# A two-layer mixed network on one core: 80 slots per expert in the second layer, modulation rows two pieces later in the queue, squares summed by TensorE

## The chip, the cores and the metric

The kernel runs on one core of one Trainium2 chip. A core has four engines that work side by side and meet only at semaphores: TensorE (PE; its weight loads are shown apart as PEld), VectorE (DVE), ScalarE (ACT) and GpSimd (POOL). A fifth, SyncE (SP), issues most of the transfers. The metric is the device time of one execution in microseconds (us), the median of three runs. All data are float32, and the trace shows each float32 matmul of the program as two records.

## The reference, cut to what matters

256 context tokens and 256 latent tokens of width 1024 go through two layers. The second layer gives only the latent tokens back.

```python
for l in range(2):
    sh1, sc1, ga1, sh2, sc2, ga2 = split(silu(c) @ mod_w[l] + mod_b[l], 6)     # and the same of c_ctx
    h = rmsnorm(x, norm1_g[l]) * (1 + sc1) + sh1
    z = h @ w_in[l]                                       # one wide product, cut into branches
    y_a, y_b, y_c = gmlp(z), attention(z), rwkv_scan(z)   # chunked MLP, latent attention, two recurrences
    x = x + ga1 * ((g_a*(y_a@w_up_a) + g_b*(y_b@w_up_b) + g_c*(y_c@w_up_c)) @ w_o[l])    # g = sigmoid(gates of z)
    h2 = rmsnorm(x, norm2_g[l]) * (1 + sc2) + sh2
    x = x + ga2 * moe(h2)
return rmsnorm(x, final_g)

def moe(t):                    # 16 experts; each token takes 2 of them, both out of one group of 4
    for e in range(16):
        out += comb[:, e] * ((silu(t @ w1[e]) * (t @ w3[e])) @ w2[e])    # 1024 -> 512 -> 1024
def rmsnorm(x, g):
    return x * rsqrt(mean(x * x) + 1e-6) * g
```

With the inputs of `setup_inputs()` the routing of the reference, worked through, gives the experts of the first layer (512 tokens) at most 103 tokens, and those of the second layer (256 tokens) these numbers: 24 23 74 57 42 22 29 27 11 14 22 13 45 37 55 17.

## The kernel before, in words

The activations `x` and `h` lie in SBUF with the features on the partitions: 8 tiles (`KT`) of 128 x 512 tokens. Each engine has its program written out by hand in the order in which it runs; nothing is moved by a scheduler. Waits are on semaphores that `OUT` counts up and `GOT` waits for.

**Weights of a layer.** `stream` lists the pieces (512 KB each, some 256 KB) in the order of use. SP issues them in that order into a ring of 4 buffers (`ring`, line 469), and each waits until TensorE is done with the piece four before it (`chunk_used`, line 465). In the merge of a layer there are 8 rounds of 5 pieces (three `gate`, two `up`), then 8 pieces `wo`. In a round TensorE makes three gate products (line 567), then three products of the branches (line 975); VectorE multiplies and adds them into `mg` (lines 1929 and 1932) once both are there.

**Modulation rows.** The merge of the first layer also computes what the modulation of both layers still lacks: 80 rows of 512 KB (`mrow`). SP loads them into 4 buffers of `mring` (line 457), between the pieces: ahead of piece number `c` of the merge it issues all rows below `rows_by(c)`, which is 80 (c - 2) / 37 rounded down, some 2.16 a piece. A row waits until VectorE has used the row four before it (`mod_row_used`). VectorE works a row off in two reductions (line 1542); ahead of the sums of round j it takes all rows below `rows_by(5j + 4)`. SP is one queue in order: while it waits for a row's buffer, the pieces behind it are not issued either.

**Experts.** The router names the tokens of each expert in slots, `CAPS[l]` to a pass: 104 in the first layer and 96 in the second. An expert over its slots makes the program run a further pass over all 16 experts with their weights loaded again (`passes`). For each expert GpSimd gathers the tokens' rows from DRAM (line 2245); TensorE turns them (`turn_x`, line 1067), makes the 1024 hidden values (`up`, line 1079: 64 columns of weights at a time, the slots stream through) and the result (`down`, line 1091: the slots are the weights, 512 columns of `w2` stream through). Weights are in two buffers: SP issues 4 MB for the next expert but one at the end of `up` (line 505), 2 MB at the end of `down` (line 508), then the store of the result (line 516). The results are gathered per token and multiplied by their weights (line 1124), and VectorE adds them to `x` (line 2112).

**The norm behind a layer.** ScalarE squares the eight tiles of `x` one by one, VectorE adds the squares into one tile (`add_square`, line 1509) between its own additions to `x`, and TensorE sums that tile over the partitions with one matmul by a matrix of ones (line 563). ScalarE takes the root, VectorE the reciprocal (line 1514) and the products with `x`; then TensorE starts the next layer (line 634).

## Time and profile before

| | us |
|---|---|
| median of 3 runs (lowest, highest) | 2261.72 (2258.09, 2267.73) |
| profiled execution, its own time | 2267.92 |
| span of its trace | 2266.1 |
| PE busy in the span | 2129.6 (94%) |
| PEld, DVE, ACT, POOL busy | 1481.8, 888.2, 489.1, 159.2 |
| merge of the first layer (583 to 867 in the trace), PE busy in it | 284, 264.1 |
| experts of the first layer (960 to 1295), PE busy | 335, 329.4 |
| experts of the second layer (1935.7 to 2235), PE busy | 299.3, 298.5 |
| from there to the end, PE busy | 31.1, 10.5 |

Times of the trace count from its first instruction. A row of a timeline gives the start, the time to the end of the last record of the group, the engine, the line, what is written and read, the number of records, and in brackets how long the engine was idle before it and what ended the idle time. Records of TensorE overlap (the next starts before the last has drained), so what one costs in a dense stretch is read from start to start.

### The profile page before, as it was taken

To read this page: it belongs to the slowest core of one execution; us is meant where nothing else is said; L and a number is where in the kernel's file an instruction comes from. 1 tells how busy PE (TensorE), PEld (TensorE's weight loads), DVE (VectorE), ACT (ScalarE), POOL (GpSimd) and SP (SyncE) were. 2 spreads that over 40 slices of the span, in tenths; PEclk is the share of its full clock that TensorE was granted. 3 is DMA by queue.
4 is the path that set the end of the run, shared out by engine and by line. 5 is a ranking of instruction groups with operands and counts; after the bars stand their busy time and mean duration, and the time that the engine had idled before them with its cause. 6 is when DMAs were issued, how large, how long until landed. Compare 5 with 4: busy or idle time off the path is not lost.

```text
span 2266.1 us, 56923 instructions
## 1 busy us (share of the span) xinstructions
PE 2129.6 (94%) x25890; PEld 1481.8 (65%) x25890; DVE 888.2 (39%) x1777; ACT 489.1 (22%) x938; POOL 159.2 (7%) x208
## 2 busy tenths in 40 slices
PE   6999999999899999799999889999999998899996
PEld 1449998445444344477777635999846887677774
DVE  3476565343287884400000248665443113100002
ACT  3313232143300002111111132332234002111111
POOL 0002133000000000110000100111200000100000
PEclk7999999999899999899999989999999999899998
DMA  7110001169466775479999321000222466699992
GB/s 264 65 38 4 4 4 46 50 223 398 163 246 221 273 281 198 154 276 366 364 370 379 114 70 55 4 4 4 72 78 73 138 227 233 251 377 381 386 380 71
DMA packets 78071, 413.90 MB, mean 183 GB/s; under 512 B 8384, under 2 KB 9600, under 8 KB 69440
## 3 DMA queue, kind: packets, MB, share of 16 engines
q1 hardware_dynamic: 52352, 334.66, 40.4%
q10 hardware_dynamic: 19328, 57.10, 6.5%
q0 software_dynamic: 6208, 19.41, 2.6%
q8 instruction: 151, 2.47, 0.4%
q14 instruction: 32, 0.26, 0.0%
HBM read 359.72 MB, written 51.42 MB: 181 GB/s over the span
## 4 chain that ended last, share of the span: by engine, by line
PE 87%; DVE 6%; DMA 3%; issue 2%; ACT 1%; POOL 0%; ACTq 0%; SPq 0%; DVEq 0%; POOLq 0%
PE ps L567 23%; PE ps L659 17%; PE ps L1079 16%; PE ps L1091 10%; PE ps L975 5%; PE ps L926 2%; PE ps L916 2%; PE ps L880 2%; PE ps L1067 1%; DMA ring<-in_gate 1%; PE ps L839 1%; PE ps L634 1%; PE ps L904 1%; PE ps L891 1%; PE ps L610 1%
## 5 line engine op out<-in xcount | busy, mean ns | idle before, releaser
L567 PE MATMUL ps<-h,ring 128*128 128x512 f32 (+1 forms) x1408 | 513.4, 523 | 17.4 <-DMA ring<-in_gate 17.4
L567 PEld LDWEIGHTS ps<-h,ring 128*128 128x128 f32 x1408 | 268.6, 192 | 252.4 <-issue 217.0
L1079 PEld LDWEIGHTS ps<-h,arena 128*64 128x64 f32 x8192 | 356.8, 138 | 26.9 <-issue 26.7
L1079 PE MATMUL ps<-h,arena 128*64 128x104 f32 (+1 forms) x8192 | 363.3, 251 | 2.5 <-ACT h L1147 2.0
L1091 PE MATMUL ps<-arena,y 128*104 128x512 f32 (+1 forms) x512 | 227.5, 597 | 1.5 <-DVE y L2096 1.5
L1147 ACT ACTIVATE arena<-ps 128x256 f32<-128x256 f32 (+4 forms) x196 | 108.4, 556 | 533.2 <-PE ps L567 411.4
L1147 ACT ACTIVATE y<-ps 128x512 f32<-128x512 f32 (+5 forms) x184 | 93.8, 510 | 505.2 <-PE ps L659 208.3
L1542 DVE CUSTOM_DVE_ANT_0 arena<-arena 128x1024 f32<-128x1024 f32 x160 | 184.0, 1220 | 0.0
L1091 PEld LDWEIGHTS ps<-arena,y 128*104 128x104 f32 (+1 forms) x512 | 82.6, 166 | 122.6 <-issue 117.7
L659 PE MATMUL ps<-y 64*64 64x64 f32 x4032 | 158.4, 220 | 0.1
L2096 DVE TENSOR_TENSOR y<-ps,y 128x416 f32<-128x416 f32 (+1 forms) x32 | 18.4, 575 | 351.1 <-PE ps L1079 351.1
L659 PEld LDWEIGHTS ps<-y 64*64 64x64 f32 x4032 | 141.5, 136 | 1.2 <-DVE y L1750 0.2
L975 PE MATMUL ps<-y,ring 128*128 128x512 f32 (+1 forms) x384 | 131.5, 500 | 5.3 <-DVE y L1915 5.3
L2245 POOL DMA_INDIRECT h<-h_rows,chosen x32 | 30.8, 961 | 1368.6 <-DVE rt L2074 584.9
L975 PEld LDWEIGHTS ps<-y,ring 128*128 128x128 f32 x384 | 75.0, 196 | 58.8 <-issue 46.7
L2099 DVE COPY rep<-ps 104x512 f32<-104x512 f32 (+1 forms) x32 | 22.0, 689 | 232.1 <-PE ps L1091 232.1
L659 PE MATMUL ps<-arena 64*64 64x64 f32 x2816 | 102.8, 219 | 3.9 <-DVE arena L1744 2.9
L1147 ACT ACTIVATE rep<-ps 128x512 f32<-128x512 f32 (+2 forms) x70 | 41.8, 597 | 260.2 <-PE ps L1091 212.5
L659 PEld LDWEIGHTS ps<-arena 64*64 64x64 f32 x2816 | 93.5, 135 | 5.8 <-issue 5.7
L567 PE MATMUL ps<-arena,ring 128*128 128x512 f32 (+1 forms) x256 | 85.9, 490 | 0.4 <-DVE arena L1932 0.4
L659 PE MATMUL ps<-arena,y 64*64 64x64 f32 x1552 | 79.2, 218 | 2.0 <-issue 2.0
L1929 DVE TENSOR_TENSOR arena<-ps,arena 128x512 f32<-128x512 f32 (+1 forms) x48 | 23.8, 550 | 141.9 <-PE ps L975 141.9
(274 smaller groups left out, 2298.6 us busy)
## 6 DMA issues: line engine op xcount, KB each, us to landing
arena<-in_w SPq DMA_DIRECT2D x30, 4096.0 KB, 15.2
arena<-in_w SPq DMA_DIRECT2D x28, 2048.0 KB, 12.6
arena<-in_mrow SPq DMA_DIRECT2D x80, 512.0 KB, 4.8
y_rows<-zeros ACTq DMA_DIRECT2D x1, 33280.0 KB, 95.8
ring<-in_gate SPq DMA_DIRECT2D x48, 512.0 KB, 4.5
ring<-in_zc SPq DMA_DIRECT2D x30, 512.0 KB, 3.3
ring<-in_mod SPq DMA_DIRECT2D x16, 512.0 KB, 5.4
ring<-in_up SPq DMA_DIRECT2D x16, 512.0 KB, 5.5
```

Source lines behind the costliest of these rows:

```text
L567: mm = pe.matmul(dst, wt[:, k * P:(k + 1) * P], rhs[:, k, t0:TOK], start=(k == 0), stop=(k == n - 1))
L659: mm = pe.matmul(ps[k, 4 * d + 2 * pair + f // 2, a:a + n * CH], lhs(k, f), rhs(k, f), start=(i == 0), stop=(i == len(terms) - 1))
L880: mm = pe.matmul(ps[:, n % 2 * 2 + q, 0:nk * P], qt[0:QK, hh, tt:tt + P], kt_[0:QK, hh, 0:nk * P], start=True, stop=True)
L916: mm = pe.matmul(ps[:, 7, t0:], wt[:, k * P:(k + 1) * P], h[:, k, t0:], start=(k == 0), stop=(k == KT - 1))
L926: mm = pe.matmul(ps[:, 7, :], h[:, 2 * i + k, t * P:(t + 1) * P], wt[:, k * 512:(k + 1) * 512], start=(i == 0 and k == 0), stop=(i == 3 an ...
L975: mm = pe.matmul(ps[:, 3 + g, t0:TOK], wt[:, at_ + k * P:at_ + (k + 1) * P], y[:, 4 * g + k, t0:TOK], start=(k == 0), stop=(k == 3))
L1079: mm = pe.matmul(ps[j * CH:(j + 1) * CH, b // 4, b % 4 * cap:(b % 4 + 1) * cap], w13[:, u, k, a:a + CH], xt_[u][:, k * cap:(k + 1) * cap], ...
L1091: mm = pe.matmul(ps[0:cap, 4 + q, :], het[u][:, k * cap:(k + 1) * cap], w2[:, u, k, q * 512:(q + 1) * 512], start=(k == 0), stop=(k == 3))
L1147: return act.activation(o, i, f, **kw)
L1542: V.tensor_tensor_reduce(mprod[:, s, :], mring[:, row % 4, :], crow[:, s, :], 1.0, 0.0, ALU.mult, ALU.add, dst[:, s:s + 1]).then_inc(*OUT( ...
L1929: TT(s_ if g else o, ps[:, 3 + g, t0:], s_, ALU.mult).then_inc(*OUT("merged", l, j, g))
L2245: pool.indirect_dma_start(xin[u][0:cap, :], None, h_rows, bass.IndirectOffsetOnAxis(chosen[0:cap, e:e + 1], 0)).then_inc(S(f"xin_in{u}"), 16)
```

## The change

Three edits. `CAPS` becomes (104, 80). SP asks `rows_by` for two pieces earlier, so that each row stands two pieces later in its queue, and goes on issuing rows ahead of the first `wo` pieces. In the norm behind a layer (`l` of 1 and 2) each square goes to its own of three buffers, TensorE multiplies every one of the eight by the matrix of ones and adds them up in bank 0, and VectorE's additions of squares are gone; the norm at the start of the first layer stays as it was.

```diff
--- before.py
+++ after.py
@@ -42,7 +42,7 @@
 PAIRS = NE // 2
 RING = 4
 SLOT = 1024
-CAPS = (104, 96)
+CAPS = (104, 80)
 MAX_PASSES = 5
 SLOTS = 520
 MOD_ROWS = 16 + 16 + 48
@@ -125,7 +125,7 @@
     "products_of_step": "p_gram p_toks p_n2 p_n4 p_x2 p_n8 p_x4 p_x8 p_h p_z p_h2 p_z1 p_u p_s",
     "products_of_inputs": "rows_turned logits v_turned kk_summed",
     "products_of_attention": "q_made k_made v_made scores prob_turned attended zb_summed v_made_raw",
-    "products_of_rest": "norm_summed read mixed routed mod_turned row_turned placed combined bias_summed offset_summed listed",
+    "products_of_rest": "norm_part norm_summed read mixed routed mod_turned row_turned placed combined bias_summed offset_summed listed",
     "step_kept_by_act": "toks_kept n2_kept n4_kept n8_kept h_kept h2_kept",
     "step_decays_by_act": "decay_in decay_out decay_end",
     "attention_by_act": "kr_spread zb_kept zb_squared zb_rooted q_kept k_kept v_stored prob pt_kept yb_kept",
@@ -449,8 +449,9 @@
 
                         sp.wait_ge(*GOT("yb_kept", 0, len(attention_pairs(0)) - 1))
                         sp.dma_start(crow, w["crow"]).then_inc(*OUT("crow_in", by=16))
-                    if l == 0 and key[0] in ("gate", "up"):
-                        while row < rows_by(5 * key[2] + (key[3] if key[0] == "gate" else 3 + key[3])):
+                    if l == 0 and key[0] in ("gate", "up", "wo"):
+                        at = 5 * key[2] + (key[3] if key[0] == "gate" else 3 + key[3]) if key[0] != "wo" else 5 * KT + key[2]
+                        while row < min(rows_by(at - 2), MOD_ROWS):
                             if row >= 4:
 
                                 sp.wait_ge(*GOT("mod_row_used", row - 4, 1))
@@ -559,8 +560,14 @@
             def norm(l):
 
                 t0 = CTX if l == DEPTH else 0
-                pe.wait_ge(*GOT("sq_added", l, 0, KT - 1))
-                pe.matmul(ps[:, 7, t0:], C(C_ONE), squares[0][:, 2, t0:], start=True, stop=True).then_inc(*OUT("norm_summed", l, 0))
+                if l == 0:
+                    pe.wait_ge(*GOT("sq_added", l, 0, KT - 1))
+                    pe.matmul(ps[:, 7, :], C(C_ONE), squares[0][:, 2, :], start=True, stop=True).then_inc(*OUT("norm_summed", l, 0))
+                    return
+                for k in range(KT):
+                    pe.wait_ge(*GOT("squared", l, 0, k))
+                    pe.matmul(ps[:, 0, t0:], C(C_ONE), squares[0][:, k % 3, t0:], start=(k == 0), stop=(k == KT - 1)) \
+                        .then_inc(*(OUT("norm_part", l, k) if k < KT - 1 else OUT("norm_summed", l, 0)))
 
             def full(dst, wt, rhs, n, t0):
                 for k in range(n):
@@ -1148,6 +1155,11 @@
 
             def square(l, which, k):
                 t0 = 0 if l < DEPTH and which == 0 else CTX if l == DEPTH else t0_of(l)
+                if l and which == 0:
+                    if k >= 3:
+                        act.wait_ge(*GOT("norm_part", l, k - 3))
+                    A_(squares[0][:, k % 3, t0:], x[:, k, t0:], ACT.Square).then_inc(*OUT("squared", l, 0, k))
+                    return
                 if k >= 3:
                     act.wait_ge(*GOT("sq_added", l, which, k - 2))
                 A_(squares[which][:, k % 2 if k else 2, t0:], x[:, k, t0:], ACT.Square).then_inc(*OUT("squared", l, which, k))
@@ -1156,7 +1168,7 @@
                 t0 = CTX if l == DEPTH else 0
                 act.wait_ge(*GOT("norm_summed", l, 0))
                 act.wait_ge(*GOT("eps_set"))
-                A_(rt[:, t0:], ps[:, 7, t0:], ACT.Sqrt, bias=eps[:, 0:1], scale=1.0 / D).then_inc(*OUT("norm_rooted", l, 0))
+                A_(rt[:, t0:], ps[:, 0 if l else 7, t0:], ACT.Sqrt, bias=eps[:, 0:1], scale=1.0 / D).then_inc(*OUT("norm_rooted", l, 0))
 
             def norm(l):
                 act.wait_ge(*GOT("mod_step", l, 0))
@@ -2113,9 +2125,6 @@
                                                in1=x[:, d, r], op0=ALU.mult, op1=ALU.add) \
                             .then_inc(*OUT(f"x_added{l}", *final_add(l, n)))
                         n += 1
-                        if s == 1 and d >= 2:
-                            add_square(l + 1, 0, d - 1)
-                add_square(l + 1, 0, KT - 1)
 
             V.memset(eps[:, 0:1], EPS).then_inc(*OUT("eps_half"))
             V.memset(eps[:, 1:2], GN_EPS).then_inc(*OUT("eps_set"))
```

**SP, merge of the first layer, around the pieces of round 3.** Names: `arena<-in_mrow` are modulation rows, `ring<-in_gate` and `ring<-in_up` the pieces of weights. Before, from the last gate piece of round 2 to the second gate piece of round 3:

```order
L469 DMA ring<-in_gate 128x1024 [waits chunk_used]
L457 DMA arena<-in_mrow 128x1024 [waits mod_row_used] x2
L469 DMA ring<-in_up 128x1024 [waits chunk_used]
L457 DMA arena<-in_mrow 128x1024 [waits mod_row_used] x2
L469 DMA ring<-in_up 128x512 [waits chunk_used]
L457 DMA arena<-in_mrow 128x1024 [waits mod_row_used] x3
L469 DMA ring<-in_gate 128x1024 [waits chunk_used]
L457 DMA arena<-in_mrow 128x1024 [waits mod_row_used] x2
L469 DMA ring<-in_gate 128x1024 [waits chunk_used]
```

The same stretch of the change:

```order
L470 DMA ring<-in_gate 128x1024 [waits chunk_used]
L458 DMA arena<-in_mrow 128x1024 [waits mod_row_used] x2
L470 DMA ring<-in_up 128x1024 [waits chunk_used]
L458 DMA arena<-in_mrow 128x1024 [waits mod_row_used] x2
L470 DMA ring<-in_up 128x512 [waits chunk_used]
L458 DMA arena<-in_mrow 128x1024 [waits mod_row_used] x2
L470 DMA ring<-in_gate 128x1024 [waits chunk_used]
L458 DMA arena<-in_mrow 128x1024 [waits mod_row_used] x2
L470 DMA ring<-in_gate 128x1024 [waits chunk_used]
```

The rows ahead of the last piece shown are those up to number 29 before and up to number 24 in the change: the same pieces, with five rows fewer in front of them.

**VectorE, end of the first layer.** `x<-ps,mod,x` adds the experts' result to `x` (16 halves of a tile), `rep<-rep` adds a square. Before:

```order
L2112 SCALAR_TENSOR_TENSOR x<-ps,mod,x 128x256 [waits products_of_rest] x11
L1509 TENSOR_TENSOR rep<-rep 128x512 [waits inputs_by_act]
L2112 SCALAR_TENSOR_TENSOR x<-ps,mod,x 128x256 [waits products_of_rest]
L1509 TENSOR_TENSOR rep<-rep 128x512 [waits readout_by_dve,inputs_by_act]
L2112 SCALAR_TENSOR_TENSOR x<-ps,mod,x 128x256 [waits products_of_rest]
L1509 TENSOR_TENSOR rep<-rep 128x512 [waits readout_by_dve,inputs_by_act]
```

The change, the whole of it up to the modulation of the next layer:

```order
L2124 SCALAR_TENSOR_TENSOR x<-ps,mod,x 128x256 [waits products_of_rest] x16
L1573 TENSOR_TENSOR mod<-mod_next,vec 128x96 [waits x_added0,param_in]
L1541 SCALAR_TENSOR_TENSOR gain<-mod,vec 128x16 [waits inputs_by_dve]
L1541 SCALAR_TENSOR_TENSOR gain<-mod,vec 128x16
L1585 TENSOR_SCALAR mu<-vec 128x15
```

Seven additions of squares have left VectorE here, and nothing is between its additions to `x`.

**TensorE, the same place.** `ps<-lora,arena` is the last product of the experts, `ps<-rep,con` the sum over the partitions, `ps<-con,y` and `ps<-h,ring` the start of the next layer. Before:

```order
L1124 MATMUL ps<-lora,arena 128x128 [waits picked_in031]
L1124 MATMUL ps<-lora,arena 128x128 x7
L563 MATMUL ps<-rep,con 128x512 [waits readout_by_dve]
L625 MATMUL ps<-con,y 128x32 [waits inputs_by_dve,param_in]
L634 MATMUL ps<-h,ring 128x512 [waits inputs_by_act,slot3]
```

The change:

```order
L1131 MATMUL ps<-lora,arena 128x128 [waits picked_in031]
L1131 MATMUL ps<-lora,arena 128x128 x7
L569 MATMUL ps<-rep,con 128x512 [waits inputs_by_act] x8
L632 MATMUL ps<-con,y 128x32 [waits inputs_by_dve,param_in]
L641 MATMUL ps<-h,ring 128x512 [waits inputs_by_act,slot3]
```

One matmul that waits for VectorE has become eight, each of which waits for a square of ScalarE. At the end of the second layer it is the same with 256 columns.

## Rows read from the trace of the kernel before

**Rows 1.** Page, part 4: the chain that ended last, by engine.

```profile
PE 87%; DVE 6%; DMA 3%; issue 2%; ACT 1%; POOL 0%; ACTq 0%; SPq 0%; DVEq 0%; POOLq 0%
```

**Rows 2.** Timeline of PE, merge of the first layer, rounds 2 to 3.

```profile
664.19 20.76 PE L567 MATMUL ps<-h,ring 128*128 128x512 f32 x48
...
695.09 7.03 PE L567 MATMUL ps<-h,ring 128*128 128x512 f32 x16
705.96 16.65 PE L567 MATMUL ps<-h,ring 128*128 128x512 f32 x32 [3.84 <-DMA ring<-in_gate]
```

**Rows 3.** Waits, 600 to 880 us: who for whom, total us, times, longest.

```profile
PE ps L567 <- DMA ring<-in_gate: 10.4, 4, 3.8
```

**Rows 4.** Timeline of SP's queue, the same place.

```profile
690.67 10.60 SPq L457 DMA_DIRECT2D arena<-in_mrow  x2
701.32 0.43 SPq L469 DMA_DIRECT2D ring<-in_gate  x1
```

**Rows 5.** Timeline of DVE, the same place.

```profile
695.29 1.89 DVE L1929 TENSOR_TENSOR arena<-ps,arena 128x512 f32<-128x512 f32 x3 [4.65 <-PE ps L975]
```

**Rows 6.** Line 1542: duration in ns, lowest, median, highest; first and last start.

```profile
L1542 DVE CUSTOM_DVE_ANT_0 arena<-arena x160: 1216/1221/1226, 619.7 to 863.2; 128x1024 f32<-128x1024 f32 x160
```

**Rows 7.** Page, part 6: DMA issues, count, KB each, us to landing.

```profile
arena<-in_mrow SPq DMA_DIRECT2D x80, 512.0 KB, 4.8
```

**Rows 8.** Timeline of PE: one `up` of the first layer, one expert of the second.

```profile
1043.69 11.63 PE L1079 MATMUL ps<-h,arena 128*64 128x104 f32 x256
...
2160.72 10.78 PE L1079 MATMUL ps<-h,arena 128*64 128x96 f32 x256
2171.44 0.88 PE L1067 MATMUL ps<-con,h 96*128 96x96 f32 x8
2172.24 7.11 PE L1091 MATMUL ps<-arena,y 128*96 128x512 f32 x16
2179.27 10.78 PE L1079 MATMUL ps<-h,arena 128*64 128x96 f32 x256
```

**Rows 9.** Timeline of PE, recurrence of the first layer: 64 weight columns, 64 streamed.

```profile
310.05 1.10 PE L659 MATMUL ps<-arena 64*64 64x64 f32 x32
310.98 1.10 PE L659 MATMUL ps<-y 64*64 64x64 f32 x32
```

**Rows 10.** Windows in the experts: length, busy us by engine, granted clock, DMA share, GB/s.

```profile
1004.80:1160.40 155.60, 155.60 (x2243) 118.52 (x2243) 10.27 (x16) 20.97 (x28) 7.83 (x8) 1.00 0.99 367
2049.43:2123.60 74.17, 74.17 (x1121) 55.26 (x1120) 4.98 (x8) 10.15 (x14) 3.67 (x4) 1.00 1.01 383
```

**Rows 11.** DMA issues, 1993 to 2197 us: count, KB each, us to landing.

```profile
arena<-in_w SPq DMA_DIRECT2D x11, 4096.0 KB, 15.4
```

**Rows 12.** Timeline of all engines, end of the first layer.

```profile
1289.22 5.62 PE L1124 MATMUL ps<-lora,arena 128*128 128x128 f32 x48 [0.40 <-DMA arena<-y_rows,index]
1289.97 3.23 DVE L2112 SCALAR_TENSOR_TENSOR x<-ps,mod,x 128x256 f32<-128x256 f32 x8 [12.18 <-PE ps L1124]
...
1301.16 1.28 ACT L1147 ACT_TABLE_LOAD   x1
...
1301.92 2.07 PE L563 MATMUL ps<-rep,con 128*128 128x512 f32 x2 [7.08 <-DVE rep L1509]
...
1304.04 0.69 ACT L1147 ACTIVATE rt<-ps,eps 128x512 f32<-128x512 f32 x1 [1.60 <-PE ps L563]
...
1310.17 9.75 PE L634 MATMUL ps<-h,ring 128*128 128x512 f32 x16 [5.93 <-ACT h L1147]
```

**Rows 13.** Window in the sum over the partitions (columns as in rows 10).

```profile
1302.00:1303.00 1.00, 1.00 (x2) 0.42 (x2) 0.01 (x1) 0.44 (x1) 0.00 (x0) 0.50 0.45 65
```

**Rows 14.** Timeline, end of the second layer.

```profile
2243.89 5.46 PE L1124 MATMUL ps<-lora,arena 128*128 128x128 f32 x32 [4.26 <-DMA arena<-y_rows,index]
...
2255.33 0.47 ACT L1147 ACTIVATE rt<-ps,eps 128x256 f32<-128x256 f32 x1 [0.45 <-PE ps L563]
```

**Rows 15.** Timeline of PE, products with 256 columns.

```profile
1907.56 3.70 PE L567 MATMUL ps<-arena,ring 128*128 128x256 f32 x16
```

## The prediction

> **What bounds the kernel now.** I read the chain of waits first: 87% of what ended last is TensorE [rows 1], and DVE has 6%. So only what shortens TensorE's own work, or an idle stretch of it, shortens the kernel. Next the timeline of PE in the three places of the change. In the merge of the first layer a round takes 30.9 us (664.19 to 695.09), and in the next one TensorE stands for 3.84 us until a gate piece lands [rows 2]; over the merge such waits make 10.4 us in 4 stretches [rows 3]. In the experts there is no gap: one expert of the second layer takes 18.55 us (2160.72 to 2179.27), of which `up` has 10.72, the turn 0.80 and `down` 7.03, from start to start [rows 8]. Between the last product of a layer (end 1294.84) and the root (1304.04) TensorE has one sum to make and waits 7.08 us for VectorE's additions [rows 12].
>
> **The modulation rows.** In round 3 SP sat from 690.67 to 701.3 on two modulation rows, and the gate piece behind them left at 701.32 [rows 4], some 4 us before TensorE got it at 705.96. VectorE had used up its rows of the round at 690.6 and waited 4.65 us for the end of round 2 [rows 5]; it frees no buffer until its sums and the first row of the next round are done. The rule is readable in the code: VectorE stops at row `rows_by(5j + 4)`, four more fit into the buffers, and before the change the second gate piece of the next round stands behind `rows_by(5j + 6)`, that is 4 or 5 rows more. Where it is 5 it blocks (30 against 25 + 4 in round 3, 41 against 36 + 4 in round 4: the two long waits); where it is 4, the third gate piece blocks. Two pieces later the second gate piece stands behind `rows_by(5j + 4)` and the third behind 2 rows more, so neither can block. The first that can is the next `up` piece, which TensorE wants 20.6 us after the round begins, while SP is free some 6 us after it (sums, one row [rows 5, 6]): 10 us to spare after landing. What could be late instead are the rows: the last of round j leave after the second gate piece of round j is used, 13.7 us into the round. But a row must wait for its buffer anyway; the ninth is free at 3.4 + 5 x 2.29 = 14.9 us, so it leaves about when it did, and lands in 4.8 us [rows 7], 2 us before VectorE wants it. VectorE needs 11 rows x 2 x 1.145 = 25.2 us (1.22 each, overlapping [rows 6]) and 3.3 for its sums (they begin at 695.3 and the second row leaves by 701.3, less 2.3 for a row and 0.4 of SP) in a round of 30.9, so it keeps 2.4 us. Taken: -10.4. Bounds: -5 if half of the waits come back as waits for `up` pieces or rows, -11.5 if a few short waits of weight loads go too.
>
> **80 slots.** `up` makes 256 records an expert. With 104 slots one takes 45.3 ns, with 96 slots 42.0, so (11.63 - 10.78) / 256 = 3.3 ns for 8 slots [rows 8], which is 2 cycles a slot at 2.4 GHz with two column halves side by side. 16 slots less are 6.7 ns a record, 1.71 us an expert, 27.3 for sixteen. The line needs that the weight loads do not bind at 35.4 ns a record. The nearest row is a stream of 64 columns with loads of 64 columns, at (310.98 - 310.05) / 32 = 29 ns [rows 9], though with 64 partitions. I take the line. The Trainium skill (TensorE: Matmul & The Clock Gate, LDWEIGHTS) puts a load at its columns over 1.2 GHz, 53 ns for 64 columns; as a floor of each record it would forbid any gain, and rows 8 and 9 are below it already, so loads must run side by side and I leave the sum as it is. `down` streams 512 columns whatever the slots: 0. The turn loads 128 columns for 96 streamed, 0.80 us; it may lose up to 0.05, taken 0. VectorE's product and ScalarE's copies get a sixth shorter under TensorE's work: 0. The router gets two instructions of one column on VectorE ahead of `passes`; TensorE waits longer for the first gathered rows: 0. What decides the number of passes: the fullest expert of the second layer has 74 tokens, under 80, so it stays at one.
>
> New period 18.55 - 1.71 = 16.84 us. Is the next expert's weight there? In a period the queue moves 6.29 MB of weights, and gather and store of 0.33 MB each (80 rows of 4 KB), together 6.95 against 7.08 MB. In the experts the DMA share is 1.01 at 383 GB/s [rows 10]. If that is the limit, a period of transfers takes 6.95 / 0.383 = 18.1 us and falls back 1.3 us each time. There is a reserve: a 4 MB load lands 15.4 us after its issue [rows 11] and is wanted 2 x 16.84 - 9.1 = 24.6 us after it, 9.2 us later. Thirteen periods lie between the first and the last load: 13 x 1.3 - 9.2 = 7.7 us of waits late in the stage. Against a limit speaks that the first layer shows a share of 0.99 at only 367 GB/s and a longer period [rows 10]; the share then says little, and the wait can be 0. I take 3. The Trainium skill (DMA: Bandwidth & Descriptors, Where 436 GB/s comes from) sets the ceiling of the 16 engines at 435 GB/s; by it 6.95 MB take 16.0 us, no load is late, and the sum is 3 us lower. Taken for this part: -27.3 + 3 = -24.3; bounds -28 and -19.6, and 0 to -5 if the weight loads bind.
>
> **Squares by TensorE.** First layer: TensorE ends the experts at 1294.84 [rows 12]. VectorE's additions to `x` run 0.40 us apart [rows 12] once the squares are gone and end near 1297, ScalarE's squares are 0.52 apart. TensorE needs two records of 512 columns for each, 0.43 us apiece (20.6 / 48 [rows 2]), so 8 x 0.86 = 6.9 us from 1294.9: 1301.9, and is the slowest of the three. The table load of 1.28 us for the root [rows 12] starts after the last square, near 1299.9, and is hidden. The root starts at 1302.0 instead of 1304.04: -2.0. The next layer's parameters, for which SP waits for the last addition, leave earlier too. Second layer, 256 columns: a record is 0.22 us (3.5 / 16 [rows 15]), 16 of them 3.5 us from 2249.35 [rows 14]: 2252.9. Here the table load decides: last square near 2251.8, load to 2253.1, root at 2253.2 instead of 2255.33: -2.1. Both rest on the full clock. Before, the sum was made at a granted clock of 0.50, the lower of the two levels, 1.2 GHz, after 7 us of idle [rows 13]; now the squares follow the products without a gap. If the clock fell all the same, 512 columns would take 8 x 1.71 = 13.7 us and the root would be 4.5 us late. On the other side `norm` and the first 9.75 us of the next layer [rows 12] would gain up to 2.7 if the clock stayed up to there (16 records at 0.43 are 6.9). Taken together: -4.1, bounds +4 and -7.
>
> **Sum.** -10.4 - 24.3 - 4.1 = -38.8 us. The profiled execution took 2267.9 (span 2266.1), which gives 2229.1. It was 6.2 above the median of the runs, 2261.7, so the median comes to 2222.9, I say 2223.
>
> **Rivals.**
> 1. The transfers bind in the second layer's experts. For it: rows 10. Against it: the reserve, and that no load is waited for now. With 7.7 us of waits, and the last load earlier by its missing gather, 2228; a queue that gets slower when it is fuller, with a period of 18.5 as now, gives 13 x 1.7 - 9.2 = 13 us, so 2233. Chance 0.25.
> 2. No transfer is late: 2220, with the clock held through the norm 2217. For it the 367 GB/s at the same share. Chance 0.3.
> 3. Weight loads bind `up` at the 42 ns of now. For it: 64-column loads over 128 partitions are shown at no shorter stream than 96. Against it: the exact line from 104 to 96, and rows 9. The 27.3 are gone, and so is the wait: 2247. Chance 0.04.
> 4. The waits of the merge move instead of going: SP stands on the same rows ahead of an `up` piece, or VectorE comes too late with its sums. For it: VectorE is busy 28.5 of 30.9 us. Then -5 instead of -10.4: 2228. Chance 0.1.
> 5. The other side: a second pass of the experts in the second layer. Its place is `passes`, its price 16 x 16.84 us and the first loads, some 285 us: about 2510, slower than before. It decides from the 81st token of one expert; the fullest has 74, so 7 tokens would have to be routed otherwise. Chance 0.01.
>
> **How the numbers follow.** The forecast (a small wait, the line in slots, the merge cleared) has 0.3, and with the rivals that makes 1. All of them but the fifth lie below 2250. About 0.5% (11 us) is what a measurement of this kernel can tell from no change; a gain under 11 us would need the third case and half of another. Faster by over 0.5%: 0.95, within: 0.03, slower: 0.02. The range goes from 2213 (all gains at their upper bounds: -11.5 - 28 - 7, with 2 us for the runs) to 2235 (the full wait of the first rival).
>
> **What would show it.** In the merge: rounds of 30.9 us throughout, no wait for gate pieces after the first, SP's long stay now ahead of `up` pieces. In the second layer's experts: `up` at 9.0 to 9.1 us and a period of 16.8 us; landing times of the 4 MB load that grow from expert to expert if the transfers bind, and waits on L1086 (`up`) late in the stage. At the layers' ends: eight pairs of records right behind the last product, 0.86 us apart, at clock 1.00. Wrong: a period above 17.5 us from the first expert on, records of 42 ns, a squares' stretch of 14 us, or more than 16 experts.

## The result, and the profile after

The changed kernel takes 2208.89 us (median of 4 runs, 2203.23 to 2213.69) against 2262.22 us of the kernel before on the same chip (4 runs): a ratio of 0.9762, 95% interval 0.9724 to 0.9799. It is 53 us faster. The forecast was 39 us faster, 2223, with a range from 2213 to 2235, so the time lies 14 us below the forecast and 4 below the range. The profiled execution took 2213.69 us (span 2211.9), the one before 2267.92, which makes 54.2 from profile to profile.

The chain of waits, which [rows 1] gives for before, in the profile after:

```profile
PE 90%; DVE 5%; DMA 2%; issue 1%; ACT 1%; POOL 0%; ACTq 0%; DVEq 0%; SPq 0%; POOLq 0%
```

TensorE ends last even more than it did. Where the 54.2 us went, read from the starts of TensorE's groups in both traces:

| stage | before | after | difference | forecast |
|---|---|---|---|---|
| start to the first gate product of the merge | 589.5 | 588.9 | -0.6 | 0 |
| merge of layer one, to the product behind its last round | 277.1 | 258.7 | -18.4 | -10.4 |
| to the experts of layer one | 96.6 | 96.5 | -0.1 | 0 |
| experts of layer one | 314.7 | 315.8 | +1.1 | 0 |
| end of layer one, to the next layer's first product | 32.3 | 29.8 | -2.5 | -2.0 |
| layer two up to its experts | 625.6 | 621.2 | -4.4 | 0 |
| experts of layer two | 300.1 | 272.5 | -27.6 | -27.3, +3 for a stall |
| end of layer two | 30.3 | 28.7 | -1.6 | -2.1 |

**Merge.** Timeline of PE in the changed kernel, the rounds that answer to [rows 2]:

```profile
662.16 20.76 PE L574 MATMUL ps<-h,ring 128*128 128x512 f32 x48
682.76 10.46 PE L982 MATMUL ps<-y,ring 128*128 128x512 f32 x24
693.06 20.76 PE L574 MATMUL ps<-h,ring 128*128 128x512 f32 x48
```

The second gate product follows the first without a gap, and seven rounds take 30.90 us each. SP's queue in the same place:

```profile
690.19 9.05 SPq L458 DMA_DIRECT2D arena<-in_mrow  x2
699.28 0.43 SPq L470 DMA_DIRECT2D ring<-in_up  x1
```

SP still stands 9 us on two rows, as in [rows 4], but what is behind them now is an `up` piece. The clock in 2 us of each kernel, granted as a share of the full 2.4 GHz (columns: length; busy us of PE, PEld, DVE, ACT, POOL; granted clock, DMA share, GB/s), first before, then after:

```profile
706.00:708.00 2.00, 2.00 (x3) 0.97 (x4) 2.00 (x5) 0.00 (x0) 0.00 (x0) 0.50 0.73 225
```

```profile
706.00:708.00 2.00, 2.00 (x6) 0.88 (x5) 2.00 (x5) 0.60 (x1) 0.00 (x0) 1.00 1.03 352
```

Before, the records behind the wait of 3.84 us ran at the lower level (0.50, 1.2 GHz), 3 in 2 us instead of 6. This is in no term of the forecast.

**Experts.** Timeline of PE, one expert of the second layer after, for [rows 8]:

```profile
2030.60 9.07 PE L1086 MATMUL ps<-h,arena 128*64 128x80 f32 x256
2039.61 0.77 PE L1074 MATMUL ps<-con,h 80*128 80x80 f32 x8
2040.34 7.09 PE L1098 MATMUL ps<-arena,y 128*80 128x512 f32 x16
2047.36 9.07 PE L1086 MATMUL ps<-h,arena 128*64 128x80 f32 x256
```

`up` takes 9.01 us from start to start, 35.2 ns a record, and the period is 16.76. No transfer is waited for. Landing times of the 4 MB load from 1918 to 2140 us (us from issue to landing), and two windows:

```profile
DMA to landing us min/median/max: 15.8/18.9/21.6
...
1963.55:2030.60 67.05, 67.05 (x1121) 47.38 (x1121) 4.72 (x8) 9.50 (x14) 3.60 (x4) 1.00 1.01 395
2047.36:2114.42 67.06, 67.06 (x1123) 47.39 (x1122) 4.72 (x8) 9.50 (x14) 3.60 (x4) 1.00 1.00 406
```

The landings rise almost expert by expert, from 15.8 us at the first load to 21.6 at the thirteenth, 0.48 us an expert, where they stayed near 15.4 before [rows 11]. So transfers need about 16.76 + 0.48 = 17.2 us an expert in this execution, not the 18.1 of the forecast, and the reserve of 9 us outlasts the stage. A share of 1.00 to 1.01 goes with 383 GB/s in [rows 10] and with 395 and 406 here.

**Ends of the layers.** Timeline of PE and ACT, end of the first layer after, for [rows 12], then the window of the squares:

```profile
1276.28 7.13 PE L569 MATMUL ps<-rep,con 128*128 128x512 f32 x16
...
1281.59 1.28 ACT L1154 ACT_TABLE_LOAD   x1
...
1283.45 0.69 ACT L1154 ACTIVATE rt<-ps,eps 128x512 f32<-128x512 f32 x1 [0.59 <-PE ps L569]
...
1289.59 9.68 PE L641 MATMUL ps<-h,ring 128*128 128x512 f32 x16 [6.00 <-ACT h L1154]
...
1277.00:1283.00 6.00, 6.00 (x15) 2.48 (x14) 1.99 (x9) 4.70 (x7) 0.00 (x0) 1.00 0.37 103
```

The squares stand right behind the last product, at full clock; the root comes 7.1 us after the end of that product at 1276.38 (forecast 7.2, before 9.2). The first products of the next layer still take 9.68 us. At the end of the second layer the table load decides, as forecast:

```profile
2196.93 3.62 PE L569 MATMUL ps<-rep,con 128*128 128x256 f32 x16
...
2199.79 1.28 ACT L1154 ACT_TABLE_LOAD   x1
2201.08 0.47 ACT L1154 ACTIVATE rt<-ps,eps 128x256 f32<-128x256 f32 x1
```

### The profile page after: what moved, and what is told of

Its sections match the earlier page's. It is cut to its first block, busy times and chain, and to the rows that moved or that the text cites. A ratio compares the mean times of both kernels' runs of the same rounds, so it can differ in the third digit from the quotient of the medians.

```text
span 2211.9 us, 56955 instructions
## 1 busy us (share of the span) xinstructions
PE 2099.7 (95%) x25918; PEld 1452.8 (66%) x25918; DVE 880.4 (40%) x1765; ACT 486.2 (22%) x938; POOL 158.7 (7%) x208
## 4 chain that ended last, share of the span: by engine, by line
PE 90%; DVE 5%; DMA 2%; issue 1%; ACT 1%; POOL 0%; ACTq 0%; DVEq 0%; SPq 0%; POOLq 0%
PE ps L574 25%; PE ps L666 18%; PE ps L1086 15%; PE ps L1098 10%; PE ps L982 6%; PE ps L933 2%; PE ps L923 2%; PE ps L887 2%; PE ps L1074 1%; PE ps L846 1%; PE ps L641 1%; PE ps L911 1%; PE ps L898 1%; PE ps L617 1%; PE ps L867 1%
## 5 line engine op out<-in xcount | busy, mean ns | idle before, releaser
L574 PE MATMUL ps<-h,ring 128*128 128x512 f32 (+1 forms) x1408 | 507.3, 518 | 7.0 <-DMA ring<-in_gate 7.0
L574 PEld LDWEIGHTS ps<-h,ring 128*128 128x128 f32 x1408 | 267.1, 191 | 237.3 <-issue 216.3
L1086 PEld LDWEIGHTS ps<-h,arena 128*64 128x64 f32 x8192 | 331.2, 139 | 27.7 <-issue 27.7
L1086 PE MATMUL ps<-h,arena 128*64 128x104 f32 (+1 forms) x8192 | 337.3, 245 | 3.2 <-ACT h L1154 1.9
L1154 ACT ACTIVATE rep<-ps 128x512 f32<-128x512 f32 (+2 forms) x70 | 41.7, 596 | 261.1 <-PE ps L1098 213.7
```

The costliest lines, as they stand in the source:

```text
L574: mm = pe.matmul(dst, wt[:, k * P:(k + 1) * P], rhs[:, k, t0:TOK], start=(k == 0), stop=(k == n - 1))
L1086: mm = pe.matmul(ps[j * CH:(j + 1) * CH, b // 4, b % 4 * cap:(b % 4 + 1) * cap], w13[:, u, k, a:a + CH], xt_[u][:, k * cap:(k + 1) * cap], ...
L1154: return act.activation(o, i, f, **kw)
```

## Experiments

All ratios are against the kernel before on the same chip, with their 95% interval. Each kernel was profiled in one execution.

### Each part alone

Only `CAPS = (104, 80)`:

> The kernel before with 80 slots in the second layer and nothing else. Theory (no load is waited for, though the transfers set the pace and the landings grow): the stage of the experts goes from 300.1 to about 272.5 us, period 16.8 us, the 4 MB load lands 15.8 us after its issue at the first expert and 20 to 22 us at the last ones; the whole kernel 27 us less. Rival (my prediction's: the stall of transfers comes, and the full change hid it by other means): 20 to 24 us less, with waits on the up products late in the stage. The merge keeps its waits of about 10 us.

Measured: 2236.65 us, 0.9876 (0.9856 to 0.9895), 27 to 28 us less. The load lands 14.9 to 18.7 us after its issue, earlier than I wrote, and nothing waits for one. The rival, a stall hidden by something else, falls. Two readings don't fit what I wrote. The stage takes 276.8 us and not 272.5: the profiled execution was the slowest of the four (2243.60), and TensorE stops in it for 2.8 and 1.4 us without waiting for data (more on such stops below). And the landings stop growing near 18 us although the transfers and the period of 16.76 are those of the changed kernel. So 17.2 us of transfers an expert is the figure of one execution.

Only the rows two pieces later:

> The kernel before with the modulation rows two pieces later in SP's queue and nothing else. Theory (waits plus clock): the seven rounds of the first layer's merge take 30.9 us each, 216.3 instead of 233.3 us, so 17 us less to the first wo piece: 11.0 of waits and 6 to 7 of products that ran at half the clock behind a wait. Rival (my prediction's step): only the waits, 10.4 us less. A third possibility is that 17 came by chance in the one profile: then the rounds here differ from 30.9.

Measured: 2247.22 us, 0.9923 (0.9905 to 0.9940), 16 to 17 us less. Its rounds, timeline of PE:

```profile
664.12 20.76 PE L568 MATMUL ps<-h,ring 128*128 128x512 f32 x48
684.73 10.46 PE L976 MATMUL ps<-y,ring 128*128 128x512 f32 x24
695.02 20.76 PE L568 MATMUL ps<-h,ring 128*128 128x512 f32 x48
```

30.9 us again. The 17 are the edit's, and the 10.4 of the forecast lie outside the interval (13.6 to 21.5 us).

Only the squares by TensorE, and the same kernel a second time:

> The kernel before with the sums of squares by TensorE and nothing else. Theory: the first layer's end 2.5 us shorter, the second layer's 1.6 us shorter, together 4 us less (2258 against 2262). Rival: the 3.7 us that the second layer's recurrence lost in the full change belong to this edit too, by the earlier parameters of the next layer: then 8 us less, and the recurrence takes 195.6 us here instead of 199.3.

> The kernel with only the squares by TensorE once more, to tell its 8 us from chance. Theory (stage by stage the edit gives 2.1 at the first layer's end, 2.0 at the second's and at most 1 behind the first; the rest of the 8 us lay in the recurrences and the merge ahead, where the program is the same): the ratio falls between 0.9970 and 0.9985, about 4 to 6 us. Rival (the edit is worth 8 by something in the second layer): the ratio is 0.996 again and the second layer's recurrence takes 226 us or less.

Measured: 0.9962 (0.9947 to 0.9976) and 0.9965 (0.9952 to 0.9978), 8 to 9 us both times, so my 4 us are too few. The ends give 2.2 to 2.5 us and 1.9 to 2.0 us in these two profiles. The second layer's recurrence, on which the rival rests, took 226.3 and 227.0 us, counted from the first turned input (`turn_v`) to the last turned result; two profiles can't settle that. Over all profiles of this study the stages look like this (mean, lowest, highest):

| us | 12 profiles with the edit | 7 without |
|---|---|---|
| recurrence of layer one (nothing differs) | 261.1 (260.0 to 262.8) | 261.3 (260.3 to 262.7) |
| end of layer one to the recurrence of layer two | 129.7 (129.4 to 130.5) | 132.4 (131.7 to 133.0) |
| recurrence of layer two | 225.8 (225.2 to 227.0) | 227.7 (225.1 to 230.1) |

From the last product of the experts to the next layer's first one it is 15.3 us in all seven and 13.2 in all twelve. With 1.9 at the second end this places 2.7 + 1.9 + 1.9 = 6.5 of the 8 to 9 us; for the rest I can name no stage. So the rival has something: behind the edit the second recurrence was never among the long ones. Half of it can be read from the traces (below, the stops of TensorE).

The three parts alone add to 16 to 17, 27 to 28 and 8 to 9: 51 to 54, the whole of the result. Within that margin they don't depend on each other.

The kernel before itself:

> The kernel before itself, for a second profile of it. The two recurrences took 262.7 and 229.1 us in its first profile, 260.0 to 262.4 and 225.0 to 230.1 in the profiles of ten other kernels in which nothing there differs. If that is chance, this profile has other lengths than the first in them, by up to 5 us in all; if it belongs to the kernel before, the same.

Measured: 2259.59 us; recurrences 262.0 and 226.0 us. So the same kernel has 3.1 us less in its second recurrence than in its first profile, nearly the 3.7 by which the changed kernel was ahead there.

### The stops of TensorE

A place where the recurrence loses time in the first profile, timeline of PE and a window; then the same place in the second profile of before and in the profile after:

```profile
1601.34 0.27 PE L659 MATMUL ps<-arena,y 64*64 64x64 f32 x2 [1.98 <-issue]
...
1600.00:1610.00 10.00, 8.62 (x231) 8.51 (x232) 3.21 (x8) 1.96 (x4) 1.21 (x2) 0.83 0.06 20
...
1595.11 0.27 PE L659 MATMUL ps<-arena,y 64*64 64x64 f32 x2 [1.72 <-issue]
...
1578.10 0.21 PE L666 MATMUL ps<-arena,y 64*64 64x64 f32 x1 [1.01 <-issue]
```

No semaphore is waited for there. But the DMA queue that the page calls "instruction" has a packet at the same moment; from 1598 to 1600 us in the first profile:

```profile
q8 instruction: 1, 0.02, 2.9%
```

It is one packet of 16 KB, and it starts at 1598.91, 0.45 us before TensorE stops. The 19 profiles have 81 stops of TensorE of over 0.2 us that no semaphore ends, up to 2.9 us long, and each of them ends 2.2 to 2.9 us after the start of such a packet. They lie at 13 places, counted in instructions from the start of TensorE's program: the same counts in every kernel, also where the edit has put more products ahead of them. The three places in the first layer lie multiples of 256 instructions apart, and so do the nine in the second layer up to its second expert. TensorE waiting for its next instructions fits all of this; no run was made to change these packets, so it is not shown as the cause.

The place above has a stop in all 19: 1.7 to 2.3 us in six of the seven without the edit, 0.7 to 1.0 in the twelve with it. The seventh, 0.85 us, is the kernel with the filler products of the next part, which also has more instructions ahead. The control is the like place in the first recurrence, ahead of everything that the edit touches: 1.5 to 2.9 us without it, 1.4 to 2.9 with it. The mean stop is 1.8 us without and 0.9 with the edit, which is half of the 1.9 us between the recurrences. A second stop, of 0.5 to 1.0 us some 98 us earlier, is in three profiles only, and these have the three recurrences over 229 us. The rest is in part the clock: behind the stop of 1.98 us above it is 0.83 over the 10 us from 1601.34 and behind one of 2.27 us it is 0.83 too, but behind the 1.72 us of the second profile, and behind stops of 1.98 and 2.27 us in two other kernels, it stays at 1.00. So the 3.1 us between the two profiles of before are the second stop with 1.4 us and the longer stop with the lower clock behind it, 1.6. Why more instructions ahead shorten the stop is open.

The kernel with only the slots has such a stop of 2.79 us at 1958.1, in the second expert, beside a packet that starts at 1958.2, with 0.83 again over the 10 us from 1960.

### Is it the clock behind the waits?

```diff
+                        if l == 0 and (j, g) in ((3, 1), (4, 1)):
+                            for _ in range(4):
+                                pe.matmul(ps[:, 7, :], C(C_ONE), h[:, 0, :], start=True, stop=True)
```

All three lines are new and stand in the kernel before, ahead of the gate products. The first is the condition for the two long waits. The products are read by nobody; they keep TensorE busy while the piece is on its way.

> The kernel before with 4 products of 512 columns (8 records) that nobody reads, put inside the two long waits of the first layer's merge, ahead of the second gate piece of rounds 3 and 4, so that TensorE is never idle for 3.8 us there. Theory (the clock falls because TensorE stood, and the 32 records behind the wait ran slower for it): granted clock 1.00 behind the two waits, 32 records in 13.7 instead of 16.5 us, so up to 5.5 us less in the merge although no wait is gone. Rival (the records behind the wait are slow for another reason, such as the piece landing in parts): they take 16.5 us again, no gain.

Measured: 2256.19 us, 0.9981 (0.9967 to 0.9995). Timeline of PE around the first of the two waits, and its window:

```profile
689.15 7.03 PE L567 MATMUL ps<-h,ring 128*128 128x512 f32 x16
696.02 3.60 PE L964 MATMUL ps<-h,con 128*128 128x512 f32 x8
699.97 14.00 PE L567 MATMUL ps<-h,ring 128*128 128x512 f32 x32 [0.36 <-DMA ring<-in_gate]
...
706.00:708.00 2.00, 2.00 (x6) 0.95 (x5) 2.00 (x5) 0.60 (x1) 0.00 (x0) 1.00 0.66 229
```

The piece lands no earlier, yet the 32 records take 14.0 instead of the 16.65 us of [rows 2], at clock 1.00: round three is 34.96 instead of 37.66 us. The clock theory holds. But four rounds together gain only 2.3 us: the wait of round six grew from 1.5 to 3.0 us, since TensorE comes earlier to a piece that lands when it did. Time won ahead of a wait was given back at the next one; it stayed only in the runs where the waits were gone.

### How far back may the rows go?

Both with nothing else of the change; the second has `at - 4`:

```diff
-                        while row < min(rows_by(at - 2), MOD_ROWS):
+                        while row < min(rows_by(at - 1), MOD_ROWS):
```

> The kernel before with the modulation rows one piece later instead of two. By the counting of rows against buffers in the prediction: one piece later the second gate piece of a round stands behind 2 or 3 rows past those that VectorE has used up, under the 4 buffers, so it cannot block; the third stands behind 4 or 5 and leaves after VectorE's sums, some 6 us into the round, landing at about 10.5 us where TensorE wants it at 13.7. Theory: rounds of 30.9 us throughout, as with two pieces. Rival (one piece is not enough): waits on the third gate piece of 0.5 to 2 us in rounds 3 and 4 with a lower clock behind them, 2 to 6 us more than with two pieces.

> The kernel before with the modulation rows four pieces later. By counting: no gate or up piece is ever behind a blocked row, so the rounds stay at 30.9 us; VectorE gets the last rows of a round about 6 us late, which TensorE does not wait for; but the last rows of all now stand among the wo pieces, behind the third of them, and the wo products or the loads of the experts' weights wait up to 6 us. So some 11 us less than the kernel before, 6 less of a gain than with two pieces. Rival (late sums of VectorE hold up TensorE's banks in the merge): rounds longer than 30.9 us, a gain of 5 us or none.

Measured with one piece: 2243.98 us, 0.9936 (0.9911 to 0.9961), rounds of 30.9 us and no wait: the counting of rows against buffers holds. With four pieces: 2259.31 us, 0.9982 (0.9966 to 0.9998), 4 us less than before instead of the 11 I wrote. The rounds are 30.9 there too. But behind the last one TensorE waits for VectorE, whose last sums stand behind late rows, and it then runs at a lower clock (timeline of DVE, then PE):

```profile
844.73 1.22 DVE L1543 CUSTOM_DVE_ANT_0 arena<-arena 128x1024 f32<-128x1024 f32 x1 [3.07 <-DMA arena<-in_mrow]
...
855.00 16.17 PE L568 MATMUL ps<-arena,ring 128*128 128x512 f32 x32 [9.18 <-DVE arena L1933]
```

The end of the merge has no round behind it in which late sums could hide. I had counted SP's queue and not VectorE's.

### Where is the limit of the transfers?

The changed kernel with `CAPS = (104, 76)`:

> The changed kernel with 76 slots in the second layer instead of 80 (the fullest expert has 74 tokens). By the line of 2 cycles a slot: 256 x 4 x 2 / 2.4 GHz = 0.85 us an expert at 3.3 ns a record for 8 slots, less on a record of 4 slots: 0.43 us an expert, 6.8 us for sixteen, a period of 16.3 us, and 2202 against 2209. Theory (transfers need about 17.2 us a period, so each landing is 0.4 us later than with 80 and the reserve is used up near the last expert): landings of the 4 MB load grow to 24 us, waits of 0 to 2 us on the last up products, 5 to 7 us less than the changed kernel. Rival A (weight loads now bind at 35 ns a record): up stays at 9.07 us, no gain. Rival B (the landings grow for another reason than the pace): they end at 21 us as with 80 slots.

Measured: 2247.29 us, 0.9928 (0.9910 to 0.9947): 38 us slower than with 80 slots, with less to compute and less to move. None of the three theories had that. `up` did get shorter (8.58 us from start to start, 33.5 ns a record), but from the sixth expert on TensorE waits for weights, 28 us in all. Timeline of PE:

```profile
1995.02 8.65 PE L1086 MATMUL ps<-h,arena 128*64 128x76 f32 x256 [1.45 <-DMA arena<-in_w]
2016.21 11.00 PE L1086 MATMUL ps<-h,arena 128*64 128x76 f32 x256 [4.81 <-DMA arena<-in_w]
```

Four runs separate the slots, the gather and the store. With 76 slots, first the gather of 80 rows, then gather and store of 80 rows:

```diff
-    pool.indirect_dma_start(xin[u][0:cap, :], None, h_rows, bass.IndirectOffsetOnAxis(chosen[0:cap, e:e + 1], 0))
+    pool.indirect_dma_start(xin[u][0:80, :], None, h_rows, bass.IndirectOffsetOnAxis(chosen[0:80, e:e + 1], 0))
...
-    sp.dma_start(rows_of[..., bass.ds(p * cap, cap), :], ye[u][0:cap, :, :])
+    sp.dma_start(rows_of[..., bass.ds(p * cap, 80), :], ye[u][0:80, :, :])
```

> The kernel with 76 slots of the run before, but each gather of the second layer brings 80 rows again (four of them stale row numbers that nobody reads); TensorE, the copies and the stores stay at 76. Theory (the gather of 76 rows is broken into many small packets, 3120 under 512 bytes in 240 us against 947, and slows the weights behind it): the small packets go back to some 950, the 4 MB loads land in 16 to 25 us instead of 28 to 34, waits of 0 to 3 us in all, period 16.35 us, whole kernel 2200 to 2208. Rival (the transfers simply cannot follow a period of 16.35 us, whatever the gather): landings and waits as with 76, 2247.

> TensorE, the copies and the router at 76 slots in the second layer, but gathers and stores both of 80 rows (four rows that nobody reads). Theory (a gather or a store of 76 rows disturbs the transfers; with 80 the queue moves 6.95 MB in some 17.2 us, as it nearly did in the changed kernel): landings of the 4 MB load grow by 0.7 to 0.9 us an expert from 16 to some 25 us, wanted at 24.1, so waits of 0 to 5 us in all late in the stage, stage 266 to 272 us, whole kernel 2200 to 2209. Rival (any period shorter than the transfers' own falls into long waits, whatever the rows): landings of 28 us and more from the sixth expert on, 2235 to 2247 as with 76.

And 80 slots with a gather of 76 rows, or a store of 76 rows, in the same two places:

> The changed kernel (80 slots), but each gather of the second layer brings only 76 rows; TensorE, copies and stores stay at 80. Theory (the number of rows in the gather makes the small packets): 16 KB fewer to move an expert and still slower, loads of 4 MB landing after more than 25 us, waits on the up products from about the fourth expert on, 2240 to 2250. Rival (only the shorter period of TensorE at 76 slots overran the transfers): as the changed kernel, 2209.

> The changed kernel (80 slots, gathers of 80 rows) with stores of 76 rows. Theory (a store of 76 rows disturbs the transfers too, since the run with gathers of 80 and stores of 76 still had loads landing after 30 us): waits on the up products, landings above 25 us, 2215 to 2235. Rival (only the shorter period at 76 slots did it there): as the changed kernel or better, 2205 to 2210, landings no later than 21.6 us.

Measured, by slots, rows gathered, rows stored:

| slots | gather | store | us | waits for weights | 
|---|---|---|---|---|
| 80 | 80 | 80 | 2208.9 | 0 |
| 80 | 76 | 80 | 2220.4 | 9.6 |
| 80 | 80 | 76 | 2234.7 | 18.3 |
| 76 | 80 | 76 | 2234.9 | 24.5 |
| 76 | 76 | 76 | 2247.3 | 27.8 |
| 76 | 80 | 80 | 2210.7 | 5.8 |

The gather of 76 costs 11.5, the store 26, and together they make the 38. I had blamed the gather alone, so I expected 2200 to 2208 with 80 rows gathered and more than 2240 with 76: wrong both times. Fewer slots gain nothing by themselves: with 80 rows moved, the last line of the table, the period is 16.3 us until the landings reach 26 us and then 17.7 (from 2058.52 to 2129.20 in 4 experts), with waits of 0.6 to 1.4 us. That is the transfers' pace, and 80 slots are already close to it. The gather's part shows in the lines of queue q0 (packets, MB, share), with 80 slots from 1960 to 2200 us, 80 and then 76 rows gathered:

```profile
q0 software_dynamic: 1632, 5.70, 7.3%
```

```profile
q0 software_dynamic: 4033, 5.48, 7.1%
```

Nearly the same bytes in 2.5 times the packets; of all packets in that stretch those under 512 bytes went from 853 to 3306. Why they multiply is not shown. For the store the landings show it. Issues of the 4 MB load from 1960 to 2120 us with the store of 76 rows (count, KB each, median us to landing; 19.3 with 80 rows):

```profile
arena<-in_w SPq DMA_DIRECT2D x8, 4096.0 KB, 28.9
```

Then stores of 88 and 84 rows, and later of 82 and 78, all with 80 slots and 80 rows gathered (the edit is the number in the store's line):

> The changed kernel with stores of 88 rows of 4 KB in the second layer instead of 80 (eight rows nobody reads). By volume alone an expert moves 6.98 instead of 6.95 MB, 0.08 us more at 405 GB/s. Theory A (what counts is how the rows divide by 16: 80 and 96 do, 76 and 104 do not): loads landing after 27 us and more, waits on the up products from about the sixth expert, 2230 or so. Theory B (a multiple of 8 is enough): as the changed kernel, 2205 to 2212, landings up to 22 or 23 us.

> The same with stores of 84 rows, 6.97 MB an expert. Theories A and B (84 is a multiple of neither 16 nor 8): disturbed as with 76 rows, landings of 27 us and more, 2228 to 2240. Theory C (only fewer rows than the slots, or 76 itself, did it): as the changed kernel, 2205 to 2212.

Measured: 88 rows 2218.81, 84 rows 2210.77 us. Theory A said 2230 for 88 (too much), A and B both said 84 is disturbed (it is hardly). C fits 84 and not 88. All of them fall; what fits the numbers for 76, 84 and 88 rows is how many equal shares, up to 16, a store can be cut into (theory D):

> The changed kernel with stores of 82 rows in the second layer (two more than it writes). Theory D, formed from the stores of 76, 84 and 88 rows: a store of n rows is spread evenly over so many of the 16 DMA engines as divide n, and the weights wait for the one with most rows. 80 is 16 x 5, 84 is 14 x 6, 88 is 11 x 8, 76 only 4 x 19, 82 only 2 x 41. A row of 4 KB takes an engine 4.096 / (405 / 16) = 0.16 us, so 36 rows more than at 80 make 5.8 us an expert: periods of 17.2 + 5.8 = 23 us late in the stage, loads landing after 30 us from the third or fourth expert on, (23 - 16.8) x 13 - 9 = 72 us more than the changed kernel, about 2280. Rival (76 was bad because it is smaller than the slots, or has an issue of its own; rows count by volume): 2210 to 2215.

> The same with stores of 78 rows. Theory D: 78 is 13 x 6, so the busiest engine has one row more than at 80, 0.16 us an expert, as with 84 rows: landings of the 4 MB load growing to 24 or 25 us, waits of 0 to 2 us in all, 2208 to 2214. Rival (fewer rows than the 80 slots is what disturbs, as with 76): 2225 to 2240, landings of 28 us and more.

| rows stored | shares x rows | rows more than at 80 | us | above 80 rows |
|---|---|---|---|---|
| 80 | 16 x 5 | 0 | 2208.9 | |
| 84 | 14 x 6 | 1 | 2210.8 | 2 |
| 78 | 13 x 6 | 1 | 2215.1 | 6 |
| 88 | 11 x 8 | 3 | 2218.8 | 10 |
| 76 | 4 x 19 | 14 | 2234.7 | 26 |
| 82 | 2 x 41 | 36 | 2291.0 | 82 |

The sets of runs can be compared to some 4 us (the kernel before had medians of 2260.1 to 2263.6 in them), so 84 and 78 rows are not told apart. 78 rows came to 2215.05 (0.9803, 0.9780 to 0.9827), 1 us over D's range and 10 under the rival's. Two rows more than 80 make the kernel 1.4% slower than the kernel before: 2290.96, a median of two runs (1.0136, 1.0103 to 1.0169). Timeline of PE with 82 rows:

```profile
2074.40 10.60 PE L1086 MATMUL ps<-h,arena 128*64 128x80 f32 x256 [3.42 <-DMA arena<-in_w]
...
2098.32 10.59 PE L1086 MATMUL ps<-h,arena 128*64 128x80 f32 x256 [5.56 <-DMA arena<-in_w]
```

From 1981.78 to 2233.71 eleven periods take 22.9 us each (theory D: 23.0); with 76 rows eight periods from 2013.76 take 19.65, where 17.2 + 14 x 0.162 makes 19.5. The total was 11 us over the 2280 of D. Half of that lies behind the experts, which D had left out: the last gather of results waits for the last store, and TensorE waits 9.6 us for it there instead of 3.8.

The shares can be counted. The last store of the second layer runs when no other transfer of its queue is left, and its packets are one of 4 KB for each row and some small ones. With 80, 84 and 76 rows:

```profile
DMA packets 96, 0.33 MB, mean 94 GB/s; under 512 B 16, under 2 KB 16, under 8 KB 96
...
DMA packets 98, 0.34 MB, mean 91 GB/s; under 512 B 14, under 2 KB 14, under 8 KB 98
...
DMA packets 80, 0.31 MB, mean 66 GB/s; under 512 B 4, under 2 KB 4, under 8 KB 80
```

That is 16, 14 and 4 small packets; 78 rows have 13, 88 have 11, and 82 have 84 packets in all, that is 2. So there is one for each share of the table. From the first to the last packet this store takes 1.5 us with 80 rows, 1.8 with 84, 1.7 with 78, 2.1 with 88, 4.1 with 76 and 8.2 with 82 (the last beside a gather). The number of shares is thus shown, and what it costs a store alone; that the weights of the stage wait for the fullest engine is inferred from the times, as no view shows the single engines. The Trainium skill (DMA: Bandwidth & Descriptors, Why a DMA increments its semaphore by 16 and not by 1) states this very rule: a transfer uses the largest number of engines up to 16 that divides the slowest dimension on both of its sides. The small packets of all six stores agree with it, and so does the order of the times. By it 96 and 80 rows are both free of the trouble; in the kernel before, the last store has 96 packets of rows and 16 small ones.

## Why the prediction was wrong

**The merge (-10.4, bounds -5 and -11.5): the step that failed.** It was the price of the waits, taken as their length alone. The mechanism is right at each point named: rounds of 30.9, no wait for gate pieces, SP's stay ahead of an `up` piece, and one piece later does as well as two. The term was undersized. In the first profile the seven rounds went from 233.3 to 216.3 us. Of these 17.0 the waits, from start to start, are 11.0. The 32 records behind each of the two long waits took 16.5 instead of 13.7 us, with the clock at 0.50 for some 5 us, which makes 5.5, and 0.5 is not placed. The working priced the clock at the layers' ends and not here, although [rows 2] had 16.65 us for 32 records where 48 take 20.76. So even its upper bound was too small. The remaining 1.4 us of the stage lie in the round ahead, where nothing of the change acts; that round is 39.5 to 43.9 us long in the profiles of this study, with either order of the rows.

**80 slots (-27.3): right.** The stage gave 27.6, the whole kernel with this part alone 27 to 28. The line of 3.3 ns for 8 slots held to 35.2 ns a record. The floor of 53 ns, which the Trainium skill (TensorE: Matmul & The Clock Gate, LDWEIGHTS) would set if loads came one after the other, does not hold for these records with 64 columns of weights.

**The stall (+3, bounds 0 and 7.7): the second step that failed.** It did not come. The pace of transfers was taken from 383 GB/s at share 1.01 [rows 10], but the queue moved 395 to 406 when the periods got shorter. 383 was what the kernel asked for: 7.08 MB in 18.55 us. Rival 2 (no transfer late, 0.3) was this case, and its time of 2220 was off by the merge and the ends. The sign given for a binding queue, landings that grow, did appear without a wait: there the queue binds, and the stage ends first. In the profile with the slots alone they stopped growing near 18 us.

**The ends (-4.1, bounds +4 and -7).** Both mechanisms came as described: each root comes 2.0 to 2.1 us earlier. Alone the edit gives 8 to 9 in two series of runs, more than the bound of -7. The term lacks the stretch between the two ends: 0.5 behind the first layer's end, 1.9 in the second recurrence, half of that a shorter stop of TensorE, and a rest of some 2 that is in no stage I can name. "The clock stays up through the norm", the upside, did not happen in the profile (9.68 us against 9.75).

**The base.** The -4.4 ahead of the second experts is in part a matter of the profiled execution: the first profile of before has 3.1 us there that its second has not. On the whole the profiles differ by 54.2 and the medians by 53.3, so the base is no part of the miss.

**The range.** By the parts run alone the merge lacked 6 to 7 us, the stall 3 and the ends 4 to 5: the 14 by which the time lies under the forecast. All three erred on one side. The low end of the range was the sum of the bounds, and the merge's own bound of -11.5 was too tight by 5, that of the ends by 1 to 2.

Rivals 3, 4 and 5 did not occur: no record of 42 ns, no moved wait, 16 experts.

## What to carry to other kernels

A wait of TensorE can cost more than its length. Here the waits of 3.7 and 3.8 us did, those of 1.4 and 1.5 us did not. Beside the wait count the records behind it that run at the lower clock, and read them from the trace: the same group with and without a wait in front.

A busy share near 1 with the GB/s beside it is a demand, not a limit, as long as nothing waits. Look whether the landings grow from one period to the next; as long as they do, that difference is the shortage of each period.

Choose the rows of a repeated transfer by how they divide (80 or 96, not 82 or 76) before looking at their volume: 76 slots had less of everything and lost 38 us against 80. The small packets of a lone store tell into how many shares it was cut.

An idle stretch of TensorE with no wait in it is worth a look at the queue named "instruction" before it is put down to chance.

## What was not expected of the hardware

Two rows more in a store of 80 cost 82 us over 16 experts, and four rows fewer 26. A gather of 76 rows went out in 4033 packets where 80 rows took 1632. After a stop of TensorE of 3.8 us some 5 us ran at clock 0.50. And TensorE stopped for 0.2 to 2.9 us at fixed places of its program, each time beside a 16 KB packet of the queue named "instruction"; with the clock behind it this makes two profiles of the same kernel differ by 3 us in one stage.
